# Expert blocks of a mixture-of-experts trunk: where in a block the next block's rows are transposed

### What does this kernel compute?

```python
def expert_block(args):
    xb, e = args          # 128 gathered rows of one expert
    return (jax.nn.silu(xb @ w1[e]) * (xb @ w3[e])) @ w2[e]

buf_y = lax.map(expert_block, (buf_x, block_expert)).reshape(R, D)
y = buf_y[dest] * g_sorted[:, None].astype(buf_y.dtype)
return jax.ops.segment_sum(y, tok_sorted, num_segments=T).reshape(B, S, D)
```

### What does the change do?

TensorE transposes the rows of block b + 1 behind the w2 products of b - 1 instead of ahead of them, directly ahead of the transposes of g. ScalarE copies the output of b - 1 (`keep_y`) and splits its piece s + 9 before it takes `xT_hi`; VectorE splits piece s + 9 before it takes `xT_lo`. No instruction is added or removed.

```diff
@@ tensor engine
                         use(b, 2)
                         use(b, 3)
-                    if b < NE - 1:
-                        turn(b + 1)
                     if b:
                         pe.wait_ge(first["gT_lo"], b)
                         if b > 1:
                             pe.wait_ge(first["y_ready"], b - 1)
                         use(b - 1, 4)
                         use(b - 1, 5)
+                    if b < NE - 1:
+                        turn(b + 1)
                     if b < NE:
                         pe.wait_ge(first["g_ready"], b + 1)
                         turn_g().then_inc(first["g_turned"], 1)
@@ scalar engine
                     if b:
                         split(s + 8)
+                        split(s + 9)
+                        keep_y(b - 1)
                     if b < NE - 1:
                         keep_x(b + 1)
-                    if b:
-                        split(s + 9)
-                        keep_y(b - 1)
                     act.wait_ge(first["g_turned"], b + 1)
                     copy_g_hi().then_inc(first["gT_hi"], 1)
```

### Where does the old version spend its time?

One profiled execution on the slowest core, in us unless ns is written; L12 is line 12 of the kernel. 1 busy time (PEld: TensorE's weight loads), 2 busy tenths in 40 slices (PEclk: granted clock), 3 DMA queues, 4 the chain that ended last, 5 costly groups with the idle time before them and its releaser, 6 DMA issues. The chain is left out here.

```text
span 3143.0 us, 31625 instructions
## 1 busy us (share of the span) xinstructions
PE 2725.7 (87%) x11824; PEld 2081.5 (66%) x11826; DVE 1892.5 (60%) x2623; ACT 1520.2 (48%) x1763; POOL 227.6 (7%) x176
## 2 busy tenths in 40 slices
PE   6999989948999999953989996898939999999488
PEld 5888767846777888743755443456737888777366
DVE  3112144357787888745243888754368888887453
ACT  4221111026677777634123554553237777777433
POOL 0000000001111111112000000100011111111200
PEclk8999989978999999975999998999969999999789
DMA  3222162148899999825011000001159999899421
GB/s 139 101 104 97 54 218 78 47 157 321 335 365 344 351 370 369 309 85 194 1 39 54 1 27 7 3 1 54 63 226 360 359 372 367 344 364 344 172 77 54
DMA packets 136134, 575.48 MB, mean 183 GB/s; under 512 B 28592, under 2 KB 40752, under 8 KB 82864
## 3 DMA queue, kind: packets, MB, share of 16 engines
q1 hardware_dynamic: 116688, 539.87, 45.7%
q0 software_dynamic: 19296, 33.60, 2.9%
HBM read 546.12 MB, written 63.96 MB: 194 GB/s over the span
## 5 line engine op out<-in xcount | busy, mean ns | idle before, releaser
L1244 DVE TENSOR_TENSOR exp_w_lo<-experts_raw,exp_w_hi 128x2048 fp32r<-128x2048 f32 x396 | 900.2, 2289 | 210.7 <-ACT exp_w_hi L1241 208.2
L1241 ACT CAST exp_w_hi<-experts_raw 128x2048 fp32r<-128x2048 f32 x396 | 754.0, 1911 | 216.1 <-PE exp_py L355 86.2
L353 PE MATMUL exp_ph<-exp_w_hi,exp_xT_hi 128*128 128x512 f32 x1056 | 422.3, 400 | 18.3 <-DVE exp_xT_lo L1232 18.3
L355 PE MATMUL exp_ph<-exp_w_hi,exp_xT_lo 128*128 128x512 f32 x1056 | 415.7, 394 | 0.0
L354 PE MATMUL exp_ph<-exp_w_lo,exp_xT_hi 128*128 128x512 f32 x1056 | 415.2, 393 | 0.0
L1643 PE MATMUL proj_pp<-at_in_chunks,at_xT 128*128 128x512 f32 (+1 forms) x640 | 241.5, 531 | 1.9 <-PEq L105 1.9
L353 PEld LDWEIGHTS exp_ph<-exp_w_hi,exp_xT_hi 128*128 128x128 f32 x1056 | 201.9, 191 | 59.8 <-issue 13.2
L353 PE MATMUL exp_py<-exp_w_hi,exp_gT_hi 128*128 128x512 f32 x528 | 219.0, 415 | 12.3 <-DVE exp_gT_lo L1238 12.3
L355 PEld LDWEIGHTS exp_ph<-exp_w_hi,exp_xT_lo 128*128 128x128 f32 x1056 | 200.7, 190 | 43.3
L354 PEld LDWEIGHTS exp_ph<-exp_w_lo,exp_xT_hi 128*128 128x128 f32 x1056 | 201.3, 191 | 40.2
L355 PE MATMUL exp_py<-exp_w_hi,exp_gT_lo 128*128 128x512 f32 x528 | 212.7, 403 | 0.0
(11 more groups left out here) (314 smaller groups left out, 4542.4 us busy)
## 6 DMA issues: line engine op xcount, KB each, us to landing
experts_raw<-in_moe_w SPq DMA_DIRECT2D x396, 1024.0 KB, 7.2
gm_in_chunks<-in_a_w_in SPq DMA_DIRECT2D x8, 2048.0 KB, 8.4
gmlp_rows<-gin_act_out SPq DMA_DIRECT2D x64, 256.0 KB, 2.0
pn_y<-pair_rows SPq DMA_DIRECT2D x16, 1024.0 KB, 6.0
gout_v<-gmlp_rows SPq DMA_DIRECT2D x16, 512.0 KB, 4.9
gout_u<-gmlp_rows SPq DMA_DIRECT2D x16, 512.0 KB, 3.9
gout_raw<-in_a_w_out SPq DMA_DIRECT2D x16, 512.0 KB, 8.6
xn_rows<-ffn_xn SPq DMA_DIRECT2D x16, 512.0 KB, 2.6
```

The lines of the kernel that those rows point to most:

```text
L353: nc.tensor.matmul(out, x[0], w[0], start=first, stop=False)
L355: return nc.tensor.matmul(out, x[1], w[0], start=False, stop=last)
L1241: return nc.scalar.copy(w_hi[:, slot], raw[:, source])
L1244: return nc.vector.tensor_tensor(w_lo[:, slot], raw[:, source], w_hi[:, slot].bitcast(F32), ALU.subtract)
```

### How long did it take before?

| | before |
|---|---|
| time, median of 3 runs | 3149.91 us (3144.23 to 3156.8) |
| the profiled execution's own time | 3144.83 us |
| its span in the trace | 3143.0 us |
| TensorE (PE) busy | 2725.7 us, 87% |
| VectorE (DVE) busy | 1892.5 us, 60% |
| ScalarE (ACT) busy | 1520.2 us, 48% |
| GpSimd (POOL) busy | 227.6 us, 7% |
| DMA | 575.48 MB, mean 183 GB/s |

### What was expected?

The prediction took TensorE to set the pace in the experts. 136 us of new loss, less 55 us of gather waits, plus 6 us for the clock gave 87 us more on 3150, about 3237 us, range 3195 to 3300.

### What happened to the run time?

Change in run time: +2.7%.

The changed kernel takes 3238.19 us (median of 4 runs, 3232.64 to 3240.27) against 3153.36 us of the kernel before (4 runs, 3144.23 to 3158.59): 1.0269 times as long, 95% interval 1.0240 to 1.0299. The profiled execution took 3232.64 us, its span is 3230.8 us, 87.8 us more than before.

What follows compares the result with a forecast made beforehand.

Steps and rivals of the forecast that it cites:

- The main cause: Before the next w1 products: the split of px no longer hides behind the w2 products, so TensorE stands there.
- The new loss per block: TensorE before the w1 products: 2.2 us lost in each of 62 blocks, 136 us, roughly 2.0 us showing as idle.
- How that loss was put together: Behind the w2 products: yo copy 1.02, xT_hi 1.02, xT_lo 1.22 us, about 3.3 us chain; transpose starts cover about 1.2 us.
- The gather waits: TensorE's waits for gathered rows vanish, as gathers get about 5.5 us more: 62 blocks times 0.88 us, 55 us gained.
- The clock: Slow TensorE clock behind some new stands: a few us to tens added, 6 us allowed.
- The sum: Whole kernel: 136 - 55 + 6 = 87 us more, on 3150 about 3237 us.
- The way to a time that is not slower: Split of px overlaps both transpose groups, block loses only 0.8 us: about 3145 us; chances faster 0.03, same 0.04.

### Why was the prediction right?

The prediction was 3237 us, slower by the split of the transposed rows that TensorE must wait for; the kernel took 3238.19 us. The direction and the main cause were right. That the total came within 2 us is luck: two of its terms were too small, on opposite sides.

**The main cause.** The transposed rows are split on ScalarE (1.01 us) and VectorE (1.23 us) before the next block's w1 products can start. Behind the w2 products only the g transposes (0.65 us) run beside that, so TensorE stands 1.91 us in each of 60 blocks. The waits of the products of w1 for `xT_lo` rose from 18.3 to 132.7 us. With the transposes at the same place, but made two blocks ahead into a second pair of buffers (and the gathers issued a block earlier), the kernel took 3073.10 us. With the transposes at their old place and only the split made late, it took 3367.98 us in one execution. What costs is that TensorE reaches the products before the split of their rows has ended, not where the transposes stand.

**The new loss per block: right in size.** Predicted 62 blocks times 2.2 us, 136 us. Measured: 60 steps of 19.92 us, where 58 of 17.77 and 2 of 16.83 us are undisturbed, 1195 - 1064 = 131 us. The part of it that shows as idle was put at 2.0 us and measured 1.91 us.

**How that loss was put together: wrong in one link.** The prediction had the copy of the output `yo` (1.02 us), the high part and the low part in one chain behind the w2 products. But the x transposes, 1.05 us, start 0.2 us ahead of that copy, and the high part can't start before they end. With the copy of `yo` taken behind the high part the kernel took 3238.42 us, the same time, and the stand was 1.88 instead of 1.91 us. The sum came out because the prediction put the copy (1.02 us) at the head of the chain, where the equally long x transposes stand in fact. It had 3.3 us of chain and 1.2 us of matmul work beside it; the trace shows 3.44 us (852.64 to 856.08) and 1.53 us.

**The gather waits: right that they vanish, too small.** Predicted 0.88 us in each of 62 blocks, 55 us gained. Measured by the kernel before with a third buffer and gathers one block earlier: 3074.07 us, and 540.3 us for the 31 steps of a layer, where the kernel before takes 578.0 and 574.4: 71.8 us. Of these 47.8 us are the waits and some 19 us lower clock, most of it behind the long waits. The waits came from the order on GpSimd, where each gather stood behind a scatter that waited for the copy of `yo`. The error of the prediction is in the baseline. The prediction compared the mean of 31 steps, 18.65 us, with an undisturbed step of 17.77 us; but the last two of the 31 do less work (16.83 and 8.05 us), so the mean to compare with is 540.3 / 31 = 17.43 us.

**The clock: the term that missed most.** Predicted 6 us. Behind 20 of the 60 stands, and once more at the end, the granted clock was at its lower level (1.2 GHz) for some 3 us, and the step took 21.5 instead of 19.9 us: 21 x 1.6 = 33 us. The prediction had seen one stand of 1.88 us without such a fall and took this for nearly all. With the split in halves the stand was 0.95 us, no step was long, and the kernel took 3137.09 us; between the spans lie 92.5 us, 59 of them from steps shorter by 0.98 us and 33 from the clock. The Trainium skill, page "TensorE: Matmul & The Clock Gate", section "HAM oscillation — how this bites in real kernels", describes this pattern for a kernel in which TensorE waits for a DMA between bursts of matmuls, and each next burst starts at half clock. The trace agrees for a part of the stands only, 20 of 60.

**The sum.** Predicted 136 - 55 + 6 = 87 us; measured 131 - 72 + 33 = 92 us within the steps, and some 4 us back outside them, most of it ahead of the first copy of `yo`, which leaves the 87.8 us between the spans. The errors of 17 us in the gather term and of 27 us in the clock term stand against each other.

**The way to a time that is not slower**, that the split overlaps the transposes so well that a block loses only 0.8 us, did not happen with a split in one piece. In two pieces it nearly did: 1.17 us per step (18.94 against 17.77), and 0.9976 of the time before.

### What carries over to other kernels?

When a transpose is moved next to its consumer, count everything between the end of the transpose and the first product that needs it, and only the matmul work that stands in that gap; a copy that runs beside the transpose and ends no later is free. If a late transfer is the complaint, give the transfer an earlier issue (here a place ahead of a scatter that waits, with one more buffer: 3074 against 3148 us) instead of moving its consumer, or put the consumer where enough work still follows it (3114 us). For a baseline, compare mean steps with undisturbed steps of the same kind, and look for a regular second length among the steps: it was the clock here.

### What did the runs show of the hardware?

- How often the clock falls goes with the length of a stand that comes once in about 20 us of matmuls: none of 60 with stands of 0.95 us, 22 of 60 with 1.88 us, 20 of 60 with 1.91 us, 57 of 60 with 2.80 us. Behind a stand of 1.91 us a fall cost 1.6 us. With 1.88 and 1.91 us the falls came regularly, behind every second or third stand.
- DMA engines at a mean busy share of 0.92 were not full: the first expert stage moved 348 GB/s at 0.92 in the kernel before, and 370 GB/s at 0.96 with early gathers.
- The issue of a gather took GpSimd a median of 2965 ns in the kernel with the x transposes between the w2 pieces, and 1017 ns in the kernel before; from issue to landing they took 10.5 and 8.1 us. That is likely part of why half of the gather waits stayed there. The issue is long where a weight split of VectorE (`exp_w_lo`, 2.29 us) is running when it starts: so it was for 89 of the 512 gathers of these rows in all eight kernels, and they took 1.7 to 3.0 us, the other 423 at most 1.04 us. In the kernel with the x transposes between the w2 pieces the split starts 0.2 us ahead of the issue, in the kernel before 0.6 us behind it. No run changed this alone. The tile views of the rows buffer (ns min/median/max), and an issue with the split beside it, kernel before and then that one:

```profile
L1285 POOL DMA_INDIRECT exp_xg<-xn_rows,exp_token x64: 984/1017/3024, 706.8 to 2901.4; - x64
776.18 1.02 POOL L1285 DMA_INDIRECT exp_xg<-xn_rows,exp_token  x1 [0.30 <-issue]
776.76 4.49 DVE L1244 TENSOR_TENSOR exp_w_lo<-experts_raw,exp_w_hi 128x2048 fp32r<-128x2048 f32 x2 [1.11 <-ACT exp_w_hi L1241]
```

```profile
L1285 POOL DMA_INDIRECT exp_xg<-xn_rows,exp_token x64: 987/2965/3023, 707.7 to 2871.8; - x64
778.42 2.97 POOL L1285 DMA_INDIRECT exp_xg<-xn_rows,exp_token  x1 [0.30 <-issue]
778.21 4.50 DVE L1244 TENSOR_TENSOR exp_w_lo<-experts_raw,exp_w_hi 128x2048 fp32r<-128x2048 f32 x2 [0.38 <-ACT exp_w_hi L1241]
```
